# A decoder layer on eight cores: a reordered beginning, x1 turned by plain transposes, weights times V by heads

## The edit

The steps of the beginning are reordered and the roots get a step of their own (`KR`) ahead of the split of unit 2; the table of Sqrt is loaded at the start. GpSimd gathers no page before the transposes of u (`UT`). The load of the convolution state goes behind unit 11 and the store of V behind unit 15 in SyncE's queue. At the passage to the FFN, x1 is made row by row first, turned by plain transposes, and scaled on ScalarE one channel tile at a time; the second half is turned behind the first pass of the first FFN unit. The two sums of squares are added inside the root, by its bias. Weights times V is made head by head, each into its own half of the partitions. There are 18 warming products at the start and 10 at the passage, where there were 12 and 8.

```diff
-WARM_UP = 12
+WARM_UP = 18
...
-    st = [("XP",), ("W", 2), ("XS",), ("K",)]
+    st = [("XP",), ("XS",), ("KR",), ("W", 2), ("K",)]
...
-        24: [("XI",)],
-        25: [("OE", 0), ("OE", 1), ("XR",), ("XT", 0), ("XT", 1), ("X1",)],
+        24: [("OE", 0)],
+        25: [("OE", 1), ("XR",), ("X1",), ("XT", 0), ("XT", 1)],
...
-    FIRST_MERGED = (U_M + 3,)
+    SPLIT_LATER = (U_M + 3, U_FI - 1)
...
-                if u == 6:
+                if u == 11:
                     sp.wait_ge(s.norm_l, KD)
                     sp.wait_ge(s.sq_ready, KD)
                     sp.dma_start(uT[:, :, NU - NT:NU - NT + HIST], state_t.rearrange("(k p) t -> p k t", p=P)).then_inc(s.ld_state, 16)
...
-                elif u == 13:
+                elif u == 15:
                     sp.wait_ge(s.v_read, 5)
...
+            def turn_x1(c):
+                pe.wait_ge(s.x1_ready, c + 1)
+                transposes(("XT", c), lambda out: [(out[:, OWN * k:OWN * k + OWN], x1[:, UC * c + P * k:UC * c + P * k + P], OWN) for k in range(KU)])
...
+                                if late and m == "ffi" and q == 0:
+                                    pe.wait_ge(s.h2_hi, k0 + kk + 1)
...
+                        if u == U_FI and q == 0:
+                            turn_x1(1)
...
-                    for k in range(KU):
-                        last = pe.matmul(ps[:, T_USES[st][1], OWN * k:OWN * k + OWN], og[:, c, P * k:P * k + P], r_diag[:], start=False, stop=(k == KU - 1))
-                    last.then_inc(s.t_done, 1)
+                    if c == 0:
+                        turn_x1(c)
...
                     for t in range(S // P):
-                        last = pe.matmul(ps[:, PO_BANK, P * p:P * p + P], v_tok[:, t, P * p:P * p + P], wgt_p[:, p % 2, t],
-                                         start=(t == 0), stop=(t == S // P - 1))
+                        for r in range(2):
+                            last = pe.matmul(ps[DH * r:DH * r + DH, PO_BANK, TQ * p:TQ * p + TQ], v_tok[:, t, P * p + DH * r:P * p + DH * r + DH],
+                                             wgt_p[:, p % 2, t, TQ * r:TQ * r + TQ], start=(t == 0), stop=(t == S // P - 1))
...
                 elif what == "XP":
+                    act.wait_ge(s.zeroed, 1)
+                    load_table(ACT.Sqrt)
...
-                    act.wait_ge(s.zeroed, 1)
                     act.wait_ge(s.ld_const, 16)
-                    load_table(ACT.Sqrt)
-                elif what == "K":
+                elif what == "KR":
...
+                elif what == "K":
                     load_table(ACT.Sigmoid)
...
-                    act.activation(r, sums[:, 2:3], ACT.Sqrt, bias=eps[0:OWN], scale=1.0 / D).then_inc(s.out_std, 1)
+                    act.wait_ge(s.out_sq, 2 if what == "XR" else 4)
+                    act.activation(r, sums[:, 1:2], ACT.Sqrt, bias=sums[:, 2:3], scale=1.0 / D).then_inc(s.out_std, 1)
+                elif what == "XT":
+                    c, = a
+                    bank, _ = t_bank(st)
+                    for kk in range(KU):
+                        k = KU * c + kk
+                        act.activation(hfH[:, k], per_k(bank, OWN)[:, kk], ACT.Identity, scale=g_ffn(k)).then_inc(s.h2_hi, 1)
...
             pool.wait_ge(s.idx_ready, 1)
+            pool.wait_ge(*t_filled(("UT",)))
+            pool.memset(qbd[:], 0.0).then_inc(s.zeroed, 1)
             for j in range(PAGES):
-                if j == PG:
-                    pool.wait_ge(*t_filled(("UT",)))
-                    pool.memset(qbd[:], 0.0).then_inc(s.zeroed, 1)
                 if j >= PG:
```

More of the change, by code:

```diff
@@ L156, in steps @@
     after[U_FO + 2 * NJ - 1] = [("YE", 1), ("Y",)]
-    FIRST_MERGED = (U_M + 3,)
+    SPLIT_LATER = (U_M + 3, U_FI - 1)
     split = U_Q + 2
     for u in range(U_Q, len(UNITS)):
-        while split < min(u + AHEAD + (u not in FIRST_MERGED), len(UNITS)):
+        while split < min(u + AHEAD + (u not in SPLIT_LATER), len(UNITS)):
             st.append(("W", split))
@@ L298, in __init__ @@
         self.h2_hi = new("h2_hi")
-        self.r_diag_ready = new("r_diag_ready")
         self.r2_ready = new("r2_ready")
@@ L353, in build @@
         g_mix = lambda k: par[:, R_GMIX + k:R_GMIX + k + 1]
+        g_ffn = lambda k: par[:, R_GFFN + k:R_GFFN + k + 1]
         ln_g = lambda k: par[:, R_LNG + k:R_LNG + k + 1]
@@ L437, in build @@
         mL = at("mL", [P, KD, OWN], F32R, X + 8192)
-        xf = at("xf", [P, 2, KU, OWN], F32, X)
-        r_diag = at("r_diag", [OWN, OWN], F32, X + 4096)
         junk = at("junk", [P, UC], F32, X + 13408)
@@ L629, in _ @@
                     elif m == "att":
-                        pe.wait_ge(s.po_lo, 3)
+                        pe.wait_ge(s.po_lo, 2)
                         r0, rh, rl, n = 0, acH[:, 0:KC], acL[:, 0:KC], OWN
@@ L635, in _ @@
                     elif m == "ffi":
-                        rows_ready = (s.h2_hi, k0 // KU + 1), t_emptied(("XT", k0 // KU))
+                        rows_ready = (s.h2_hi, k0 + 1), t_emptied(("XT", k0 // KU))
                         r0, rh, rl, n = 0, hfH, hfL, OWN
@@ L683, in _ @@
                     transposes(st, lambda out: [(out[:, OWN * k:OWN * k + OWN], both[:, c, P * k:P * k + P], OWN) for k in range(KU)])
[L684 to L689, removed]
-                        for k in range(KU):
-                            pe.matmul(ps[:, b, OWN * k:OWN * k + OWN], xo[:, UC * c + P * k:UC * c + P * k + P], ident[0:OWN, 0:OWN],
-                                      start=(k == 0), stop=False)
                 elif what == "XT":
@@ L696, in _ @@
                     if c == 0:
[L697 to L700, removed]
-                        last = pe.matmul(ps[:, T_USES[st][1], OWN * k:OWN * k + OWN], og[:, c, P * k:P * k + P], r_diag[:], start=False, stop=(k == KU - 1))
-                    last.then_inc(s.t_done, 1)
+                        stay_warm(10)
+                    if c == 0:
+                        turn_x1(c)
                 elif what == "FT":
@@ L769, in load_table @@
             def load_table(function):
-                act.activation(dummy[:, tables.n:tables.n + tables.up()], eps, function)
+                act.activation(dummy[:, tables.n:tables.n + tables.up()], small[:, 30:31], function)
             def split_hi(u):
@@ L885, in _ @@
                     act.wait_ge(s.po_done, PAIRS)
[L886 to L889, removed]
+                    act.copy(acH[:, 0:KC, 0:TQ], ps[:, PO_BANK, 0:KC * TQ].rearrange("p (k c) -> p k c", c=TQ)).then_inc(s.po_hi, 1)
                 elif what == "SC":
@@ L1084, in _ @@
                 elif what == "POE":
[L1085 to L1089, removed]
+                    dve.wait_ge(s.po_hi, 1)
+                    dve.tensor_tensor(acL[:, 0:KC, 0:TQ], ps[:, PO_BANK, 0:KC * TQ].rearrange("p (k c) -> p k c", c=TQ),
+                                      acH[:, 0:KC, 0:TQ], ALU.subtract).then_inc(s.po_lo, 1)
                 elif what == "PN":
@@ L1135, in _ @@
                     dve.wait_ge(s.out_sq, c + 1 if what == "OE" else c + 3)
[L1136 to L1142, removed]
+                    if c == 0:
+                        dve.tensor_scalar(sums[:, 2:3], sums[:, 0:1], 1.0 / D, EPS, ALU.mult, ALU.add).then_inc(s.ss_ready, 1)
+                    if c == 0 or what == "YE":
+                        dve.tensor_tensor(og[:, c], bank[0:OWN], gpost[:, 0 if what == "OE" else 1, UC * c:UC * c + UC], ALU.mult).then_inc(read, 1)
                 elif what == "XT":
@@ L1145, in _ @@
                     bank, read = t_bank(st)
[L1146 to L1151, removed]
+                    dve.wait_ge(s.h2_hi, KU * c + KU)
+                    for kk in range(KU):
+                        k = KU * c + kk
+                        last = dve.scalar_tensor_tensor(out=hfL[:, k], in0=per_k(bank, OWN)[:, kk], scalar=g_ffn(k), in1=hfH[:, k],
+                                                        op0=ALU.mult, op1=ALU.subtract)
+                    last.then_inc(read, 1)
                 elif what in ("X1", "Y"):
                     late = what == "Y"
-                    if late:
-                        dve.wait_ge(s.out_std, 3)
-                        ordered(dve.reciprocal(r_y, r_y))
+                    r = r_y if late else r_o
+                    dve.wait_ge(s.out_std, 3 if late else 1)
+                    ordered(dve.reciprocal(r, r))
                     dve.wait_ge(s.ld_own, 32)
@@ L1159, in _ @@
                         cols = slice(UC * c, UC * c + UC)
+                        if c == 1 and not late:
+                            bank, read = accumulator("o1")
+                            dve.tensor_tensor(og[:, c], bank[0:OWN], gpost[:, 0, cols], ALU.mult).then_inc(read, 1)
                         dve.wait_ge(*acc_emptied(f"{'y' if late else 'o'}{c}"))
-                        dve.scalar_tensor_tensor(out=yy[:, c] if late else x1[:, cols], in0=og[:, c], scalar=r_y if late else r_o,
```

(1 more changed line is left out.)

## What the kernel has to compute

```python
h = rms_norm(x, g_pre_mix)
proj = h @ w_in                                   # glu | q | k | v | gates
u = glu[..., :C] * sigmoid(glu[..., C:])
conv_d = silu(layer_norm(depthwise_conv(concat(buf, u)))) @ w_conv_out
att_d = stick_breaking(q, k_all, v_all, att_bias) @ w_att_out
merged = sigmoid(gates[..., :D]) * conv_d + sigmoid(gates[..., D:]) * att_d
x = x + rms_norm(merged @ w_o, g_post_mix)        # x1
hf = rms_norm(x, g_pre_ffn) @ w_ffn_in
ff = (silu(hf[..., :FF]) * hf[..., FF:]) @ w_ffn_out
x = x + rms_norm(ff, g_post_ffn)
```

## The kernel as it stood

| what | value |
|---|---|
| time, median of 3 runs (lowest, highest) | 260.49 us (257.3, 260.67) |
| profiled execution, span of the slowest core (core 5) | 259.0 us |
| spans of the eight cores | 253.5 to 259.0 us |
| busy: TensorE, VectorE, ScalarE | 94%, 79%, 68% of the span |
| chain that ended last: TensorE, ScalarE, DMA queue of SyncE, DMA | 72%, 9%, 6%, 5% |
| bytes moved | 70.42 MB, 272 GB/s on average |

### Profiler output for the unedited kernel

How to read it: one execution, slowest core, us unless ns; L and a number is a source line. 1 busy time by engine, 2 the same in 40 slices (tenths; PEclk the granted TensorE clock), 3 DMA queues, 4 the chain that set the end, 5 groups by cost and what they waited for, 6 DMA issues and landing times.

```text
span 259.0 us, 3342 instructions; the slowest of 8 cores (253.5 to 259.0 us)
## 1 busy us (share of the span) xinstructions
PE 243.1 (94%) x1255; PEld 166.2 (64%) x1255; DVE 204.8 (79%) x188; ACT 175.0 (68%) x258; POOL 26.8 (10%) x23
## 2 busy tenths in 40 slices
PE   7699879999999989999999999999999999999990
PEld 6689778777685646567565676566666666665550
DVE  0479196899960999999969997879999988967843
ACT  1579496833125989997485784898778878757901
POOL 0000026000000888400000000000000000000000
PEclk9799979999999999999999999999999999999998
DMA  6898999999100899999599999799999999999401
GB/s 104 231 282 220 361 334 323 323 299 350 58 0 22 280 294 328 306 328 415 182 285 315 333 347 406 235 309 318 338 334 347 353 340 354 287 340 377 176 0 43
DMA packets 14552, 70.42 MB, mean 272 GB/s; under 512 B 2932, under 2 KB 3700, under 8 KB 7300
## 3 DMA queue, kind: packets, MB, share of 16 engines
q1 hardware_dynamic: 13256, 66.01, 77.6%
q0 software_dynamic: 1280, 4.20, 5.1%
HBM read 69.38 MB, written 0.82 MB: 271 GB/s over the span
## 4 chain that ended last, share of the span: by engine, by line
PE 72%; ACT 9%; SPq 6%; DMA 5%; issue 3%; DVE 2%; DVEq 0%; ACTq 0%
PE ps L655 50%; PE ps L602 11%; DMA w_raw<-w_units 5%; ACT w_hi L780 5%; PE ps L535 3%; SPq L493 3%; SPq L492 2%; PE ps L552 2%; PE ps L722 1%; ACT keysT L851 1%; PE ps L712 1%; ACT L771 1%; DVE w_lo L968 1%; PE ps L701 1%; PE ps L732 1%
## 5 line engine op out<-in xcount | busy, mean ns | idle before, releaser
L968 DVE TENSOR_TENSOR w_lo<-w_raw,w_hi 128x2048 fp32r<-128x2048 f32 (+1 forms) x58 | 129.7, 2250 | 30.3 <-ACT w_hi L780 30.3
L780 ACT CAST w_hi<-w_raw 128x1024 fp32r<-128x1024 f32 (+1 forms) x116 | 113.1, 1034 | 13.0 <-DMA w_raw<-w_units 8.2
L655 PE MATMUL ps<-w_hi,hfH 128*68 128x512 f32 x88 | 24.2, 397 | 0.0
L655 PE MATMUL ps<-w_lo,hfH 128*68 128x512 f32 x88 | 23.8, 392 | 0.0
L655 PE MATMUL ps<-w_hi,hfL 128*68 128x512 f32 x88 | 23.8, 392 | 0.0
L1189 POOL DMA_INDIRECT pages<-cache_k,idx x8 | 12.9, 1616 | 65.2 <-DVE idx L1022 35.6
L535 PE MATMUL ps<-hH,w_hi 128*128 128x258 f32 x64 | 11.8, 311 | 6.5 <-ACT w_hi L807 3.6
L655 PEld LDWEIGHTS ps<-w_lo,hfH 128*68 128x68 f32 x88 | 12.1, 138 | 8.2
L655 PEld LDWEIGHTS ps<-w_hi,hfL 128*68 128x68 f32 x88 | 12.1, 138 | 8.1
L655 PE MATMUL ps<-w_hi,hoH 128*68 128x512 f32 (+1 forms) x56 | 16.9, 424 | 0.0
L655 PEld LDWEIGHTS ps<-w_hi,hfH 128*68 128x68 f32 x88 | 11.4, 139 | 6.4
(11 more groups left out here) (180 smaller groups left out, 381.5 us busy)
## 6 DMA issues: line engine op xcount, KB each, us to landing
w_raw<-w_units SPq DMA_DIRECT2D x56, 1024.0 KB, 11.7
xT<-x_t SPq DMA_DIRECT2D x8, 258.0 KB, 9.2
w_raw<-w_units SPq DMA_DIRECT2D x8, 256.0 KB, 9.3
w_raw<-w_units SPq DMA_DIRECT2D x2, 512.0 KB, 11.5
gpost<-g_post SPq DMA_DIRECT2D x1, 512.0 KB
u_out<-uT SPq DMA_DIRECT2D x1, 256.0 KB
xo<-x_own SPq DMA_DIRECT2D x1, 256.0 KB
y_out<-yy SPq DMA_DIRECT2D x2, 128.0 KB
```

Source lines behind the costliest of these rows:

```text
L655: last = pe.matmul(ps[0:n, b, :], rows_[:, k0 + kk, r0:r0 + n], w[:, u % (RAW if w is w_lo else SPL), kk], start=(first and q == 0 and kk ...
L780: act.copy(w_hi[:, u % SPL, k0:k1], w_raw[:, u % RAW, k0:k1]).then_inc(s.hi_done, 1)
L968: dve.tensor_tensor(w_lo[:, u % RAW, 0:nk], w_raw[:, u % RAW, 0:nk], w_hi[:, u % SPL, 0:nk], ALU.subtract).then_inc(s.lo_done, 1)
```

## On the chip

Faster: a run takes 1.4% less time than it did.

The changed kernel took 255.95 us (median of 4 runs, lowest 255.42), the kernel before beside it 260.06 us (median of 4). The ratio is 0.986, with a 95% interval of 0.981 to 0.991: faster by 1.4%, where 2.6% had been forecast. The time lies inside the forecast range of 250.5 to 257.5 us; the change is within 2%, which had been given a chance of 0.36, against 0.6 for more than 2%. The highest time, 271.78 us, is of an execution in which two cores ran at a lower granted clock; ratios leave such executions out.

What follows compares the result with a forecast made beforehand. TensorE, busy 94% of the span, was taken to bound the kernel; gains of 4.3 us at the start, 2.2 us before the FFN and 0.2 us at the finish sum to 6.7 us, 260.5 to 253.8 us, range 250.5 to 257.5.

Steps and rivals of the forecast that it cites:

- Weights times V: Product of weights and V between keys and FFN: same columns as before, so given no gain.
- The beginning: TensorE's wait for square roots before the last pair of keys, 2.8 us, and slow stretch behind it, 1.5 us: 4.3 us.
- The passage: From w_o to the FFN: 1.74 us for x gone, 0.9 us shorter step, less 0.4 us second transposes: 2.2 us.
- The end: At the end of the kernel: one addition goes away, 0.2 us.
- The way to a slower kernel: Key pages land after 81 us and hold the keys' transposes 10 us, about 266 us; chance of slower 0.04.

## Looking back

### Why the prediction was right in direction and too large by more than half

The forecast was 253.8 us, a gain of 6.7 us, in the range 250.5 to 257.5; measured were 255.95 us, a gain of about 4 us. The time is inside the range, but in part by luck: the largest term was sized at more than twice its worth, and a gain that had been put at nothing made up for some of it.

**The main cause of the measured outcome** is the stretch from the keys (the products at the beginning) to the first FFN product, which became 3.2 us shorter on every one of eight cores (118.3 to 115.1 us); 0.25 us of it return as transposes inside the FFN, so 3.0 us are won. With the passage to the FFN changed alone, that stretch was 115.8 us; with the beginning changed alone, it stayed at 118.3 us. So 2.2 us net are the passage, and the 0.8 us left are put down to weights times V, the one other product that the change touches there; no run changed it alone. The beginning adds less, 0.8 us on the mean core (the weight units behind the keys start at 36.9 us instead of 37.7), and late loads of weights took 0.8 us back on the mean core of the first profile. The sum, 3.0 + 0.8 - 0.8 = 3.0 us, comes close to the 3.1 us by which the mean span fell, from 255.2 to 252.1 us. The time counts the slowest core, and the rest of the 4 us is there: it lay 3.8 us above the mean core in the profile before and 1.7 us above it after.

**The beginning, forecast at 4.3 us: the step that failed.** The forecast counted the 2.89 us for which TensorE waited for ScalarE's square roots, and 1.5 us of slow products behind that wait. Both were real, and the new order removes the wait: none of 32 cores with the roots first waits for them. But both were read on the slowest core of one execution. Of the eight cores of that execution three did not wait for roots at all, and the other four waited 0.4 to 1.6 us. The forecast named this as a reason why less may show, and still put the whole into its sum. The wait lasts as long as the load of unit 2 is late, and that changes from core to core. In the mean of eight cores the beginning gave 0.8 us. Changed alone it gave 0.6% (0.2 to 1.0%), 1.5 us: 0.8 us on the mean core, and 0.7 us by which the slowest core came nearer to the mean. How much of that is the order of the roots stays open: with the roots alone put back, one measurement gave 254.9 us, as the changed kernel, and another 257.3 us (253.2 to 259.5) beside 254.8 us.

The slow products behind the wait belong to TensorE's clock. On that slowest core the granted clock was 1.00 from 25 to 31 us, TensorE then waited 2.89 us, and between 36 and 39 us it was granted 0.54 on average, most of it at the lower of the two levels, 1.2 of 2.4 GHz. The start of the units behind the keys came 7.44 us after the roots on this core, and 5.95 us after them on the slowest core of the changed kernel, so the clock cost 1.5 us, as forecast. On the latter the same stretch has 1.00. Removing the wait for roots does not rule such stretches out: when the changed kernel was measured again, one core was granted 0.56 from 30 to 32 us without that wait, and started its units at 39.12 us.

**The passage, forecast at 2.2 us: right in its sum.** The forecast took away the 1.74 us that put x into PSUM, let the step from the product of w_o to the FFN shrink from 3.9 to 3.0 us, and added 0.4 us for the second transposes. Measured were 1.74 us gone, 3.21 us between w_o and the FFN instead of 3.89, and 0.25 us for the second transposes: 2.2 us. Two terms were off by 0.2 us each and cancelled.

**Weights times V, forecast at nothing because it has the same columns: missed.** One pair of heads took 0.94 us with 128 columns of which half were thrown away; as two products of 64 columns, each into its own half of the partitions, it takes 0.62 us in the chain (first line before, second after):

```profile
113.52 0.94 PE ps L722 x8
```

```profile
109.03 0.62 PE ps L717 x16
```

All four pairs took 3.62 us in the chain before and 2.31 us after, 1.3 us less; transposes and products next to them took 0.5 us longer, which leaves the 0.8 us. The 16 records of one pair take 39 ns each, where half of the former 117 ns would be 59 ns, so the two halves do not simply run one behind the other. The Trainium skill (TensorE: Matmul & The Clock Gate, Part 3: Packing small matmuls — row/col tiling) says that products in different tiles of the array run at the same time; the trace agrees in part, with 0.62 us where full overlap would give 0.47 us by halving. The weight loads became shorter as well, 138 ns each instead of 192, and no run separates the two.

**The end, forecast at 0.2 us for one addition less, gave less than 0.1.** The addition went away, but VectorE's product with the gain still waits for ScalarE's square; the last square began 1.67 us before the last sum in the old kernel and 1.61 us in the new one.

**Loads, not in the forecast.** It expected the gain to hold because VectorE and ScalarE had room behind it, and had no term for the loads of weights. In the FFN TensorE uses up a unit in 2.77 us (5.53 us for two in the chain). The loads of the slowest changed core run without a pause (windows of 20 us: busy time of TensorE, its weight loads, VectorE, ScalarE and GpSimd, granted clock, DMA share, GB/s):

```profile
160.00:180.00 20.00, 20.00 (x93) 12.16 (x92) 18.00 (x14) 19.72 (x29) 0.00 (x0) 1.00 1.00 335
180.00:200.00 20.00, 20.00 (x93) 12.14 (x92) 19.71 (x17) 15.24 (x21) 0.00 (x0) 1.00 1.00 338
200.00:220.00 20.00, 20.00 (x95) 12.20 (x94) 16.31 (x14) 15.18 (x21) 0.00 (x0) 1.00 0.99 332
```

At 335 GB/s a unit of 1.05 MB takes 3.13 us, an estimate from these rows, 0.36 us more than its products, so the lead of the ring of loaded units melts from unit to unit. The kernel before reached the end before the lead was used up, on all eight cores; the changed one, which starts the FFN with less time behind it, used it up on six of eight in that execution and lost up to 2.3 us, and on none when it was measured again. What a core lost is set by how late its loads were: ScalarE's last split of a loaded unit ahead of the square of the first half of y started up to 16.84 us after the first product of the output unit in the kernel before, and up to 19.55 us after it in the changed one, and each core lost what it had over 17.2 us, to within 0.05 us. With half the bytes of the last twelve units that split started at 12.98 us and no core lost anything. The Trainium skill (HBM Reference, Specifications (TRN2)) gives about 358 GB/s for a core whose neighbour loads as well; the trace's 335 GB/s lie a little below.

**The way to a slower kernel did not occur.** The forecast feared that the key pages, gathered behind the transposes of u, would land late and hold TensorE for 10 us. They did not: the stretch that holds their use is 118.3 us with the beginning changed alone, as before.

### What to carry to other kernels

A time that is the slowest of eight cores must be forecast from all eight: look at the same wait on each core, and count what the mean core has of it apart from what one late core has. A step that waits for a load must not stand in an engine's program ahead of one that others wait for. Before counting a gain ahead of a stretch where loads run without a pause, compare the time of a load with that of its use there: what is won in front of it shortens the lead.

### What was not expected of the hardware

In weights times V, products into the two halves of the partitions took 0.62 us for a pair of heads instead of the 0.94 us of the full ones. Loads of the same kernel ran far enough behind in one execution to stop TensorE on six of eight cores (up to 2.3 us), and in another on none (0.08 us on one). What decided was one moment: each core lost what its last split ahead of the square came later than 17.2 us behind the first product of the output unit. And the start of the units behind the keys differed by 1.6 to 7.3 us between the cores of one execution, with the same program on each.
